# Last expert pass: column halves in the last blocks, y added in two rounded parts, the first tile's scaling on ScalarE

**Trace summary.** How to read it: one execution, slowest core, us unless ns; L and a number is a source line. 1 busy time by engine, 2 the same in 40 slices (tenths; PEclk the granted TensorE clock), 3 DMA queues, 4 the chain that set the end, 5 groups by cost and what they waited for, 6 DMA issues and landing times.

```text
span 1226.2 us, 16203 instructions
## 1 busy us (share of the span) xinstructions
PE 1183.0 (96%) x6491; PEld 672.0 (55%) x6491; DVE 394.2 (32%) x648; ACT 224.7 (18%) x386; POOL 81.6 (7%) x243
## 2 busy tenths in 40 slices
PE   9999999999999999799999989999999998999996
PEld 8999999985435354243434343535435343543532
DVE  4648586756243413021211111221212121221222
ACT  5533772233101010000101010101101010110111
POOL 4100000010201001101100010101001010110000
PEclk9999999999999999899999999999999999999999
DMA  7543226598999999999999999999999999999994
GB/s 230 170 157 113 93 104 253 188 341 343 410 427 426 428 426 425 410 428 426 424 429 426 426 425 421 421 425 426 427 426 427 426 427 428 427 423 428 427 421 168
DMA packets 54591, 443.70 MB, mean 362 GB/s; under 512 B 5324, under 2 KB 5420, under 8 KB 23536
## 3 DMA queue, kind: packets, MB, share of 16 engines
q1 hardware_dynamic: 53152, 439.91, 87.0%
q0 software_dynamic: 1216, 2.68, 1.0%
q10 hardware_dynamic: 144, 0.04, 0.0%
HBM read 440.63 MB, written 1.98 MB: 361 GB/s over the span
## 4 chain that ended last, share of the span: by engine, by line
PE 84%; DMA 13%; issue 2%; DVE 1%; POOLq 0%; ACT 0%; POOL 0%; DVEq 0%; SPq 0%; ACTq 0%
PE ps L1663 29%; PE ps L1725 18%; DMA wexp<-in_w_gate_up_dram 10%; PE ps L1561 8%; PE ps L1300 7%; PE ps L1301 7%; PE ps L1302 7%; DMA wexp_low<-in_w_down_dram 2%; PE ps L1577 2%; PE ps L1578 1%; PE ps L1611 1%; PE ps L1406 1%; PE ps L1569 1%; PE ps L1675 1%; PE ps L1523 0%
## 5 line engine op out<-in xcount | busy, mean ns | idle before, releaser
L1663 PE MATMUL ps<-wexp,xt 128*64 128x512 f32 (+1 forms) x2048 | 464.0, 604 | 19.0 <-DMA wexp<-in_w_gate_up_dram 12.6
L1663 PEld LDWEIGHTS ps<-wexp,xt 128*64 128x64 f32 (+1 forms) x2048 | 145.4, 133 | 265.2 <-issue 264.5
L1725 PE MATMUL ps<-wexp,act_t 128*64 128x512 f32 (+1 forms) x1104 | 227.2, 593 | 5.6 <-issue 4.2
L1725 PEld LDWEIGHTS ps<-wexp,act_t 128*64 128x64 f32 (+1 forms) x1104 | 81.5, 131 | 136.5 <-issue 136.4
L1215 DVE TENSOR_TENSOR y<-y,ps 128x1024 f32<-128x1024 f32 x51 | 60.7, 1218 | 210.6 <-PE ps L1578 208.6
L794 ACT ACTIVATE g<-g 128x512 f32<-128x512 f32 x33 | 20.8, 630 | 547.9 <-DVE g L1229 547.9
L1300 PE MATMUL ps<-act_h,split 128*128 128x384 f32 x352 | 117.9, 335 | 0.0
L1302 PE MATMUL ps<-act_h,split 128*128 128x384 f32 x352 | 117.6, 334 | 0.0
L1301 PE MATMUL ps<-act_l,split 128*128 128x384 f32 x352 | 117.6, 334 | 0.0
L1561 PEld LDWEIGHTS ps<-pick,xn 128*128 128x128 f32 x768 | 91.1, 196 | 14.8 <-issue 14.8
L1561 PE MATMUL ps<-pick,xn 128*128 128x128 f32 x768 | 94.1, 283 | 1.7 <-POOL pick L561 1.7
(11 more groups left out here) (315 smaller groups left out, 972.5 us busy)
## 6 DMA issues: line engine op xcount, KB each, us to landing
wexp<-in_w_gate_up_dram SPq DMA_DIRECT2D x92, 2048.0 KB, 24.6
wexp<-in_w_down_dram SPq DMA_DIRECT2D x48, 2048.0 KB, 27.0
wexp<-in_w_gate_up_dram SPq DMA_DIRECT2D x38, 1024.0 KB, 24.5
wexp<-in_w_down_dram SPq DMA_DIRECT2D x20, 1024.0 KB, 12.0
raw<-in_w_in_dram SPq DMA_DIRECT2D x19, 1024.0 KB, 5.1
wexp_low<-in_w_gate_up_dram SPq DMA_DIRECT2D x17, 1024.0 KB, 24.4
wexp_high<-in_w_gate_up_dram SPq DMA_DIRECT2D x16, 1024.0 KB, 23.0
wexp_low<-in_w_down_dram SPq DMA_DIRECT2D x5, 1024.0 KB, 23.1
```

The source lines that it names most:

```text
L1663: i_ = pe.matmul(ps[s0:s0 + w, b, :], xt[:, k, s0:s0 + w], weights(k, x)[:, at_:at_ + UC], start=k == 0, stop=k == CB - 1)
L1725: i_ = pe.matmul(ps[s0:s0 + w, 6 + c, :], act_, weights(CB + m, x)[:, D * kk + UC * c:D * kk + UC * c + UC], start=k == 0, stop=k == CB - 1)
```

**Timings so far.**

| what | before |
|---|---|
| median of 3 runs (lowest to highest) | 1228.41 us (1227.81 to 1228.77) |
| the profiled execution's own time; its span | 1227.76 us; 1226.2 us |
| TensorE busy | 1183.0 us, 96% of the span |
| VectorE, ScalarE busy | 394.2 us, 224.7 us |
| DMA over the span | 361 GB/s, about 426 GB/s in most slices of the expert passes |
| last pass: first gate_up product to last store | from 1157.6 us to the end |

**Computes.**

```python
def expert(hb, e):                    # hb: the rows routed to expert e
    gu = hb @ w_gate_up[e] + b_gate_up[e]           # 1024 -> 2048
    gate, up = jnp.minimum(gu[:, :1024], 7.0), jnp.clip(gu[:, 1024:], -7.0, 7.0)
    act = (up + 1.0) * (gate * jax.nn.sigmoid(1.702 * gate))
    return act @ w_down[e] + b_down[e]              # 1024 -> 1024

x = x + mixer(rms_norm(x, norm1_g))
x = x + sum over the top 4 experts of gate * expert(rms_norm(x, norm2_g), e)
y = rms_norm(x, final_norm_g)         # x * rsqrt(mean(x * x) + 1e-6) * g, by row
```

**Patch.** In the last pass the last two gate_up blocks are multiplied column half by column half, and the last w_down block too, whose second half is now loaded by column halves. y is split on VectorE into a rounded part and a rest, and each is added by its own float32r product; the tiles of y are added at other places (tile 2 after the first turn, the second turn inside the first w_down block, tile 1 after that block, tile 0 after the next). ScalarE keeps the first turned half before it activates the second. In the final norm VectorE multiplies the first tile by the gain ahead of the norm's factor, and ScalarE applies the factor. Apart from this, the load of the router weights shares a semaphore with the loads behind it.

```diff
             for c in range(2):
                 for x in range(len(ids)):
-                    sp.dma_start(wexp[...][:, D * k:D * k + D], exp_two(ids[x], EXP_U // 2 - 1)[:, D * (2 + k):D * (3 + k)]).then_inc(last_landed[k][x], 16)
+                    sp.dma_start(wexp[...].rearrange("p (k n) -> p k n", n=D)[:, :, UC * c:UC * c + UC],
+                                 exp_two(ids[x], EXP_U // 2 - 1).rearrange("p (k n) -> p k n", n=D)[:, 2:4, UC * c:UC * c + UC]).then_inc(last_landed[c][x], 16)
...
# ScalarE, in a pass
+                activate(0)
                 if last:
+                    keep_turned()
+                    activate(1)
                     act.preload_act_table(ACT.Sqrt)
...
# ScalarE, at the end
             act.activation(rt[:, 40:40 + TT], rt[:, 44:44 + TT], ACT.Sqrt).then_inc(r3_out, 1)
+            act.wait_ge(gained, 2)
+            act.wait_ge(r3_out, 1)
+            act.activation(y[:, 0, :], y[:, 0, :], ACT.Copy, scale=rt[:, 40:41]).then_inc(out_final[0], 1)
...
# VectorE, in the last pass
                 for t in range(TT):
                     add_to_tokens(it, t)
+                    if not split:
+                        dve.wait_ge(y_added, it * TT + (t + 1))
+                        if t == 0:
+                            link(dve.tensor_copy(ident_r[:], ident[:]))
+                        link(dve.tensor_copy(y_h[:, t], y[:, t]))
+                        dve.tensor_tensor(y_l[:, t], y[:, t], y_h[:, t].bitcast(F32), ALU.subtract).then_inc(y_split, 1)
...
# VectorE, at the end
+            def gain_early(c):
+
+                dve.wait_ge(sq3, 1 + 2 * c)
+                dve.tensor_tensor(y[:, 0, UC * c:UC * c + UC], ps[:, c, :], fnb[:, UC * c:UC * c + UC], ALU.mult).then_inc(gained, 1)
+
             for c in range(2):
                 dve.wait_ge(last_combined, TT * c + TT)
                 i_ = dve.bn_stats(bn[:, c, :], ps[:, 4 + c, :])
+                gain_early(c)
...
             dve.wait_ge(r3_out, 1)
-            gain(0, slice(0, D))
             gain(1, slice(0, D))
...
# TensorE
             def keep_tokens(t, c):
 
-                pe.matmul(ps[:, 2 * t + c, :], ident[:], y[:, t, UC * c:UC * c + UC], start=True, stop=False)
+                pe.wait_ge(y_split, t + 1)
+                for part in (y_h, y_l):
+                    pe.matmul(ps[:, 2 * t + c, :], ident_r[:], part[:, t, UC * c:UC * c + UC], start=part is y_h, stop=False)
...
-                for k in range(CB):
+                steps = [(k, (0, 2) if half else (0, 2, 1, 3)) for k in range(CB)]
+                if last:
+                    steps[CB - 2:] = [(k, bs) for bs in ((0, 2), (1, 3)) for k in (CB - 2, CB - 1)]
+                for k, bs in steps:
...
+                turn(it, 0, fine, 2 if half else 1)
                 if last:
-                    pe.wait_ge(y_added, it * TT + TT)
                     keep_tokens(2, 0)
                     keep_tokens(2, 1)
-                turn(it, 0, fine, 2 if half else 1)
-                if last:
-                    pe.wait_ge(up_clipped, it * 2 + 2)
-                    keep_tokens(1, 0)
-                if not half:
-                    turn(it, 1, fine)
-                if last:
-                    keep_tokens(1, 1)
...
                 for m in range(CB // 2):
                     if fine or m % 2 == 0:
                         landed(CB + m)
+                    if last and m == CB // 2 // 2:
+                        pe.wait_ge(act_t_low, it + 1)
+                    last_one = last and m == CB // 2 - 1
-                    for kk in range(2):
+                    for kk, c in [(kk, c) for c in range(2) for kk in range(2)] if last_one else [(kk, c) for kk in range(2) for c in range(2)]:
...
+                        if last and m == 0 and kk == 0 and c == 1:
+                            turn(it, 1, fine)
                     if last and m == 0:
+                        pe.wait_ge(up_clipped, it * 2 + 2)
+                        keep_tokens(1, 0)
+                        keep_tokens(1, 1)
+                    if last and m == 1:
                         keep_tokens(0, 0)
+                        pe.wait_ge(act_t_low, it + 1)
                         keep_tokens(0, 1)
```

More of the change, by code:

```diff
@@ L243, in hawk_gmlp_moe_streaming_step @@
         squares3 = at("squares3", 126976, [P, 2, UC])
+        y_h = at("y_h", 126976, [P, TT, D], F32R)
+        y_l = at("y_l", 189440, [P, TT, D], F32R)
+        ident_r = at("ident_r", 186880, [P, P], F32R)
         lam8 = small[:, 128:152]
@@ L260, in hawk_gmlp_moe_streaming_step @@
         beside_landed = sem("beside_landed")
-        last_landed = [[sem(f"last_landed{k}{x}") for x in range(2)] for k in range(2)]
+        last_landed = [[sem(f"last_landed{c}{x}") for x in range(2)] for c in range(2)]
         last_gate_up = sem("last_gate_up")
@@ L281, in hawk_gmlp_moe_streaming_step @@
         st_packed, st_turned, st_ready = sem("st_packed"), sem("st_turned"), sem("st_ready")
-        sq2, r2_in, r2_out, xn2_ready, y_turned, yt_ready, wr_loaded, wr_ready = (
+        sq2, r2_in, r2_out, xn2_ready, y_turned, yt_ready, wr_ready = (
             sem("sq2"), sem("r2_in"), sem("r2_out"), sem("xn2_ready"), sem("y_turned"), sem("yt_ready"),
-            sem("wr_loaded"), sem("wr_ready"))
+            sem("wr_ready"))
         logits_mm, top_ready, top_exp, mask_ready, pos_mm, post_mm, gat3_ready, gtab_ready = (
@@ L301, in hawk_gmlp_moe_streaming_step @@
         out_high, gate_ready = sem("out_high"), sem("gate_ready")
-        r3_mean = sem("r3_mean")
+        y_split, gained = sem("y_split"), sem("gained")
         pick_early, xt_first, first_gathered, mrg_read = sem("pick_early"), sem("xt_first"), sem("first_gathered"), sem("mrg_read")
@@ L467, in _ @@
             load_pass(LOADS[LAST], later, ids, lambda n: RINGS, True)
-            for k in range(2):
+            for c in range(2):
                 for x in range(len(ids)):
-                    sp.dma_start(wexp[(PLACES[NU] - 2 * len(ids) + 2 * x + 1) % RINGS][:, D * k:D * k + D],
-                                 exp_two(ids[x], EXP_U // 2 - 1)[:, D * (2 + k):D * (3 + k)]).then_inc(last_landed[k][x], 16)
+                    sp.dma_start(wexp[(PLACES[NU] - 2 * len(ids) + 2 * x + 1) % RINGS].rearrange("p (k n) -> p k n", n=D)[:, :, UC * c:UC * c + UC],
+                                 exp_two(ids[x], EXP_U // 2 - 1).rearrange("p (k n) -> p k n", n=D)[:, 2:4, UC * c:UC * c + UC]).then_inc(last_landed[c][x], 16)
             sp.wait_ge(wexp_used, later + (LOADS[LAST] + 8))
@@ L542, in _ @@
             pool.wait_ge(mrg_ready, CB)
-            pool.dma_start(wr[:], w_router.rearrange("o (c p) e -> p (o c) e", p=P)).then_inc(wr_loaded, 16)
+            pool.dma_start(wr[:], w_router.rearrange("o (c p) e -> p (o c) e", p=P)).then_inc(late_loaded, 16)
             for k in range(3):
@@ L790, in experts_pass, with activate, keep_turned @@
             def experts_pass(it, used, loads, last, half=False, gain=n2p):
-                for j in range(1 if half else 2):
+                def activate(j):
                     act.wait_ge(clipped, it * 2 + (j + 1))
                     act.activation(g1[:, j], g1[:, j], ACT.Silu, scale=ALPHA).then_inc(silu_done, 2 if half else 1)
+                def keep_turned():
+                    act.wait_ge(act_turned, it * 2 + 1)
+                    act.activation(act_t[:, 0:4, :].rearrange("p c s -> p (c s)"), ps[:, 0, :], ACT.Copy).then_inc(act_t_high, 1)
+                activate(0)
                 if last:
+                    keep_turned()
+                    activate(1)
                     act.preload_act_table(ACT.Sqrt)
                 else:
+                    if not half:
+                        activate(1)
                     evacuate_tokens(it + 1, (0,), gain)
-                act.wait_ge(act_turned, it * 2 + 1)
-                act.activation(act_t[:, 0:4, :].rearrange("p c s -> p (c s)"), ps[:, 0, :], ACT.Copy).then_inc(act_t_high, 1)
-                if not last:
+                    keep_turned()
                     evacuate_tokens(it + 1, (1,), gain)
@@ L1086, in _ @@
             i_.then_inc(st_ready, 1)
-            dve.wait_ge(wr_loaded, 16)
+            dve.wait_ge(late_loaded, 5 * 16)
             dve.tensor_tensor(wr[:], wr[:], n2c.unsqueeze(2).broadcast_to([P, CB, NE]), ALU.mult).then_inc(wr_ready, 1)
-            dve.wait_ge(late_loaded, 4 * 16)
             link(dve.tensor_copy(bdn_hl[:], bdn[:]))
@@ L1269, in _, with summed @@
             dve.wait_ge(y_added, (groups_on * OVER_GROUP + LAST) * TT + TT)
+            def summed(t):
+                return ps[:, 2 * t:2 * t + 2, :].rearrange("p a b -> p (a b)")
             def gain(t, cs):
-                dve.scalar_tensor_tensor(out=y[:, t, cs], in0=ps[:, 2 * t:2 * t + 2, :].rearrange("p a b -> p (a b)")[:, cs],
-                                         scalar=rt[:, 40 + t:41 + t], in1=fnb[:, cs], op0=ALU.mult, op1=ALU.mult).then_inc(out_final[t], 1)
```

(57 more changed lines are left out.)

**Predicted.** The prediction took the weight stream, not TensorE, to bound the last pass. Work behind the landing 0.56 us longer plus perhaps 0.2, combine about 0.1 earlier, first store 0.3 later: about +0.1 us, giving 1228.5 us, range 1227.0 to 1230.0.

**Outcome.** The kernel needs nearly the same time, 0.14% more.

| what | before | after |
|---|---|---|
| median of 16 runs each (lowest to highest) | 1228.43 us (1226.35 to 1229.41) | 1229.89 us (1228.37 to 1231.26) |
| ratio, 95% interval | | 1.0014 [1.0008, 1.0021] |
| the profiled execution; its span | 1227.76 us; 1226.2 us | 1229.82 us; 1228.3 us |

The changed kernel is slower by 1.46 us, a small difference but clear of the noise. First the chain of waits of its last 61 us (start us, duration us, what), which answers to the earlier trace rows: L1756 is the down product, L1641 the turn, L1648 the add of y in rounded parts, L1792 and L1793 the combine.

The account below looks back on a forecast made before the run.

Parts of the forecast that it names:

- forecast of no change: Whole kernel: 1228.5 us, range 1227.0 to 1230.0; faster 0.08, within 0.2% 0.82, slower 0.10.
- What bounds the pass: Last pass: the wexp_low landing, 29.98 us after issue, holds the down product; finishing gate_up's first half early only lengthens the wait.
- Work added behind the landing: TensorE behind the landing: second turn and eight rounded products, 2.47 us against 1.91; 0.56 us longer, perhaps 0.2 more in switches.
- The column order of the last down block: Last down block: first half released one step sooner, 0.87 us, nearly all of it shortening the eviction and combine chain.
- The end: Final scaling and stores: first store starts some 0.3 us later, the rest sooner; an earlier second store gains nothing.
- The sum: All terms of the last pass together: about +0.1 us.
- The clock: TensorE idles some 3 us before the landing; lower clock for the first down steps gives about 1231 us; slower 0.10.

**Why the forecast of no change was wrong.**

**The main cause.** The change is slower because it moves TensorE work from a wait that cost nothing to a stretch where every product counts. In the last pass TensorE waits for the w_down block in wexp_low, which lands when the saturated weight stream delivers it. Before the change the second turn and most adds of y were done ahead of that landing; after it the second turn and tile 1's adds stand behind it. With those alone put back, the stretch from the landing to the last down product fell from 17.59 to 15.48 us, and the kernel took 1227.0 us, 0.75 us less than the kernel before (ratio 0.9993 [0.9984, 1.0002], so no slower than it beyond the noise), instead of 1.46 us more. The prediction had seen that this work moves behind the landing; what failed is its sum, which let the gains cancel it.

**What bounds the pass: right.** The prediction said that the landing sets the start of the down product and that finishing the first half of gate_up earlier only lengthens the wait. The wait grew from 1.4 to 3.1 us. The landing itself moved between 1195.4 and 1197.7 us over all traces, with 1196.57 before the change, and did not follow it: the 1.1 us by which it came later in the changed kernel's trace were there some 120 us before the last pass, and two kernels that keep the loads in shorter pieces landed earlier than the kernel before.

**Work added behind the landing: the term that was mis-sized.** The prediction took eight rounded products at 0.23 us each and the turn at 0.63, less the 1.91 us of the old add, and allowed 0.2 us for switches: 0.76 us in all. Measured were 1.32 us (17.59 against 16.27). The turn took 0.68 us. The two tiles took 1.13 + 1.12 = 2.25 us where the forecast had 1.84: the first product after a switch took 0.34 us to the next start instead of 0.23. The down products, cut into four runs by the work between them, took 1.94 + 1.87 + 3.58 + 7.02 = 14.41 us. Before they took 3.65 + 9.62 and the last step to 1212.84 us, 14.11 in all, in two runs. All that the switches and the cut runs add is 0.76 us (1.32 less 0.56) instead of 0.2. This is the step that failed, 0.56 us of the sum.

**The column order of the last down block: right in kind, a little less in size.** The first half is free one step earlier, and the time from the last down product to the last combine fell from 3.99 us to 3.24 to 3.26, in every trace of the new order. That is 0.74 us where nearly 0.87 was expected. The rest is a wait for the second half: VectorE ends its eviction at 1216.81 us, and the combine's seventh product takes 0.36 us in the chain instead of 0.23.

**The end: right.** The prediction said that an earlier second store gains nothing, so that the first store sets the end, and that it would be issued about 0.3 us later. It was issued 3.86 us after the last combine instead of 3.54, and in all eight traces the end came 5.83 to 5.92 us after it. The step was sized right. Sharing the scaling with ScalarE therefore bought nothing: the tile that is stored first still had to wait for a product with the gain (0.68 us, in the chain) and then for ScalarE (1.15 us). With the old scaling put back as well, the first store came 3.35 us after the last combine, and the kernel took 1225.96 us, ratio 0.9986 [0.9977, 0.9995].

**The sum.** It was given as about +0.1 us, but its own terms (0.76 longer, 0.87 shorter, 0.3 later) add to +0.2. With 0.56 us more for the switches, 0.13 less from the column order and under 0.1 more at the end, it comes to the +0.96 us by which the way from the landing to the end grew in the traces (29.63 to 30.59 us).

**The clock: a way to slower that was seen and given a small chance, and that may hold the rest.** The median moved by 1.46 us, 0.5 more than that. The prediction named a fall of the clock behind the longer wait as the strongest way to slower, and gave any slowing a chance of 0.10. In the changed kernel's own trace the wait was 3.12 us and the clock stayed at 1.00. In the changed kernel with only the last loads taken back to rows, the wait was 3.08 us, the granted clock behind it was 0.53 and 0.60, close to the lower of its two levels (1.2 and 2.4 GHz), and the first eight records of the down product took 3.57 us instead of 1.94. With tile 2 behind the landing too, the wait was 4.0 us, the clock fell to 0.50, and the stretch took 20.03 us; fifteen idle products in the wait brought it to 18.50 us and the time from 3.61 us above the kernel before to 2.14. With eleven idle products in its wait the changed kernel was 0.79 us above the kernel before, near the 0.96, but the interval (-0.4 to 1.8 us) holds 1.46 too. The Trainium skill, page "TensorE: Matmul & The Clock Gate", section "What's actually happening", says that the throttled clock is the default and that activity releases it. The traces agree as far as they go: both waits that were filled with products that nobody needs were followed by 1.00, two of the three unfilled ones were not. If the clock fell in half of the changed kernel's executions, an estimate from the 1.6 us that the fall cost in the kernel with loads by rows, it would add some 0.8 us. In how many it fell is not shown, since only one of them has a trace, and 0.5 us is within the noise.

**What to carry to other kernels.**

Where a load lands at a time that the stream sets, the work ahead of the landing is free and the work behind it is paid in full: move work ahead of it until the wait is used up, not the other way. A longer wait is not free either if the clock falls behind it, as it did here behind one of 3.08 and one of 4.0 us; with fifteen products that nobody needs in the wait of 4.0 us, the kernel was 1.5 us faster by its median. Count each visit that cuts a run of products, not only the products. When the stores run back to back to the end, as here, only the issue of the first one counts, so shorten the path to the first stored tile, not the sum of all scalings.

**What the runs showed of the hardware.**

Cutting a run of products with products of another kind costs more than the products' spacing suggests. In the changed kernel's timeline of TensorE, the rounded products between two runs of float32 down products:

```profile
1201.84 0.59 PE L1756 MATMUL ps<-wexp,act_t 128*64 128x512 f32 x1
...
1202.37 0.50 PE L1648 MATMUL ps<-y_h,ident_r 128*128 128x512 f32 x1
1202.71 0.40 PE L1648 MATMUL ps<-y_l,ident_r 128*128 128x512 f32 x1
1202.94 0.39 PE L1648 MATMUL ps<-y_h,ident_r 128*128 128x512 f32 x1
1203.17 0.40 PE L1648 MATMUL ps<-y_l,ident_r 128*128 128x512 f32 x1
1203.50 0.64 PE L1756 MATMUL ps<-wexp,act_t 128*64 128x512 f32 x1
```

The rounded products start 0.23 us apart in a row, but the second starts 0.34 us after the first, and the next down product 0.33 us after the last. The last down product is followed after 0.53 us instead of 0.43. One such visit thus costs about 0.3 us beside its products. In the kernel with tile 2 behind the landing too and idle products in its wait, eight rounded products stood together and took 2.04 us, 0.91 more than four, so the extra is paid once for each visit. It need not come from the change of kind: in the combine, where products of one kind follow each other, the first one after a short wait for VectorE also takes 0.34 us to the next start (1216.87 to 1217.21 us). What causes it is not shown.

A wait of 3.1 us ended with a full clock in one trace and with half the clock in another, with the same work ahead of it. The last pass is not the only place, and shorter waits are hit too. In the pass ahead of it a block of gate_up waits for its load, 2.33 us in the trace of the kernel before and 2.31 us in that of the changed kernel, each time behind a block of the same kind at full speed:

```profile
1127.85 8.78 PE L1663 MATMUL ps<-wexp,xt 128*64 128x512 f32 x32 [2.33 <-DMA wexp<-in_w_gate_up_dram]
1129.06 7.09 PE L1698 MATMUL ps<-wexp,xt 128*64 128x512 f32 x32 [2.31 <-DMA wexp<-in_w_gate_up_dram]
```

Over the first 3.1 us of the block the granted clock was 0.53 in the first case and 1.00 in the second. In the eight traces 27 such blocks of 32 records come after a wait of 1.9 to 3.1 us for their load; 14 took 8.4 to 8.8 us and 13 took 7.09. Of the 20 that come after a shorter wait all took 7.09. So a single trace is no proof that a wait is harmless, and the change took its last wait from 1.40 us, among those never followed by a fall here, to 3.12.
